# The closing stage of a hybrid mixer in a new order, with two attention products abreast, pairs written out on TensorE and meta values over all rows

**Profile.** How to read it: one execution, slowest core, us unless ns; L and a number is a source line. 1 busy time by engine, 2 the same in 40 slices (tenths; PEclk the granted TensorE clock), 3 DMA queues, 4 the chain that set the end, 5 groups by cost and what they waited for, 6 DMA issues and landing times.

```text
span 2054.2 us, 31036 instructions
## 1 busy us (share of the span) xinstructions
PE 1986.9 (97%) x11878; PEld 1703.5 (83%) x11878; DVE 1058.5 (52%) x1616; ACT 737.5 (36%) x1159; POOL 64.2 (3%) x112
## 2 busy tenths in 40 slices
PE   7999998999999999999999999999998989999998
PEld 6777766788887888878899998999888879999886
DVE  4666666566525355552535545555655454444433
ACT  4333332333224232331435454555533233323222
POOL 2000000000002000000100000000000010000000
PEclk8999998999999999999999999999999999999999
DMA  5322222222233232223232222222222313333331
GB/s 158 77 67 63 61 52 62 72 72 71 87 109 92 82 103 87 87 89 116 72 93 73 73 73 73 73 66 80 62 62 62 103 43 111 92 92 91 94 111 52
DMA packets 244005, 167.32 MB, mean 81 GB/s; under 512 B 5293, under 2 KB 231701, under 8 KB 243910
## 3 DMA queue, kind: packets, MB, share of 16 engines
q1 hardware_dynamic: 242224, 160.98, 27.4%
q10 hardware_dynamic: 1286, 4.23, 0.6%
q0 software_dynamic: 400, 0.72, 0.1%
HBM read 163.81 MB, written 2.10 MB: 81 GB/s over the span
## 4 chain that ended last, share of the span: by engine, by line
PE 77%; issue 18%; DVE 3%; ACT 1%; DMA 0%; POOL 0%; ACTq 0%; SPq 0%; POOLq 0%; DVEq 0%
PE pj L1626 9%; PE pj L1628 9%; PE pj L1627 9%; PE pj L1179 5%; PE pj L1180 5%; PE pj L1178 5%; PE zz L1179 2%; PE zz L1178 2%; PE zz L1180 2%; PE pj L1235 2%; PE zz L1235 2%; PE pj L1237 2%; PE pj L1236 2%; PE zz L1237 2%; PE zz L1236 2%
## 5 line engine op out<-in xcount | busy, mean ns | idle before, releaser
L1903 DVE TENSOR_TENSOR w_lo<-raw,w_hi 128x1024 fp32r<-128x1024 f32 x299 | 365.2, 1222 | 307.2 <-ACT w_hi L626 302.3
L626 ACT ACTIVATE w_hi<-raw 128x1024 fp32r<-128x1024 f32 x299 | 314.5, 1053 | 209.9 <-PE tr L1237 139.9
L1626 PE MATMUL pj<-x_hi,w_hi 128*128 128x258 f32 (+1 forms) x1280 | 367.8, 287 | 4.4 <-issue 4.4
L1628 PE MATMUL pj<-x_hi,w_lo 128*128 128x258 f32 (+1 forms) x1280 | 361.5, 282 | 0.0
L1627 PE MATMUL pj<-x_lo,w_hi 128*128 128x258 f32 (+1 forms) x1280 | 361.5, 282 | 0.0
L1178 PE MATMUL pj<-x_hi,w_hi 128*128 128x512 f32 x760 | 309.0, 407 | 1.7 <-ACT gate L695 1.7
L1179 PE MATMUL pj<-x_lo,w_hi 128*128 128x512 f32 x760 | 303.5, 399 | 0.0
L1180 PE MATMUL pj<-x_hi,w_lo 128*128 128x512 f32 x760 | 301.3, 396 | 0.0
L1626 PEld LDWEIGHTS pj<-x_hi,w_hi 128*128 128x128 f32 x1280 | 241.3, 189 | 8.8 <-issue 4.8
L1627 PEld LDWEIGHTS pj<-x_lo,w_hi 128*128 128x128 f32 x1280 | 241.8, 189 | 0.8
L1628 PEld LDWEIGHTS pj<-x_hi,w_lo 128*128 128x128 f32 x1280 | 241.9, 189 | 0.0
(11 more groups left out here) (566 smaller groups left out, 3523.0 us busy)
## 6 DMA issues: line engine op xcount, KB each, us to landing
raw<-in_l_w_in_dram SPq DMA_DIRECT2D x113, 512.0 KB, 4.0
raw<-in_w_in_dram SPq DMA_DIRECT2D x64, 512.0 KB, 4.1
raw<-in_w_up_gate_dram SPq DMA_DIRECT2D x44, 512.0 KB, 3.9
raw<-in_l_w_out_dram SPq DMA_DIRECT2D x32, 512.0 KB, 3.6
raw<-in_w_down_dram SPq DMA_DIRECT2D x22, 512.0 KB, 3.5
raw<-in_w_proj_conv_dram SPq DMA_DIRECT2D x8, 512.0 KB, 3.9
raw<-in_w_proj_attn_dram SPq DMA_DIRECT2D x8, 512.0 KB, 4.1
raw<-in_w_out_dram SPq DMA_DIRECT2D x8, 512.0 KB, 3.6
```

Source lines behind the costliest of these rows:

```text
L626: act.activation(w_hi[:, slot], raw[:, slot], ACT.Copy).then_inc(hi_done, 1)
L1626: pe.matmul(dst, w_hi[:, slot, k, :], hi[:, k, tok], start=(k == 0), stop=False)
L1628: ins = pe.matmul(dst, w_lo[:, slot, k, :], hi[:, k, tok], start=False, stop=(k == KD - 1))
L1903: dve.tensor_tensor(w_lo[:, slot], raw[:, slot], w_hi[:, slot].bitcast(F32), ALU.subtract).then_inc(lo_done, 1)
```

**Timings so far.**

| what | before |
|---|---|
| median of three runs | 2058.24 us |
| the profiled execution: time, span | 2056.02 us, 2054.2 us |
| TensorE matmul (PE) busy | 1986.9 us (97%) |
| VectorE (DVE) busy | 1058.5 us (52%) |
| ScalarE (ACT) busy | 737.5 us (36%) |
| mean granted TensorE clock | 0.985 |
| DMA | 167.32 MB, mean 81 GB/s |

**Computes.**

```python
def stick_breaking_attention(q, k, v):        # 16 heads of 64
    for q0, q1 in [(0, 16)] + [(s, s + 128) for s in range(16, 528, 128)]:
        z = einsum(q[q0:q1], k[:q1]) / 8
        causal = s_idx < t_idx
        log_beta = log_sigmoid(z)
        log_fail = where(causal, log_beta - z, 0)
        survive = cumsum(log_fail, reverse) - log_fail
        a = where(causal, exp(log_beta + survive), 0)
        o = a @ v[:q1]

def hybrid_mixer(xn, w_in, conv_w_mix, w_proj_conv, w_proj_attn, b_gate, w_out):
    b_c, c_c, h_c, q, k, v, g_conv, g_attn = split(xn @ w_in)
    branch_conv = (b_c * causal_dwconv_2(c_c * h_c, conv_w_mix)) @ w_proj_conv
    branch_attn = stick_breaking_attention(q, k, v) @ w_proj_attn
    merged = sigmoid(g_conv + b_gate[0]) * branch_conv + sigmoid(g_attn + b_gate[1]) * branch_attn
    return merged @ w_out
```

**Change tried.** On TensorE the loop over pairs is written out. Each closing branch has its own order on all three engines instead of sharing the pair's: the rests of the convolution's input (`rest_conv`) are taken inside the last running sum of the pair before, the last pair's scores are issued earlier or later among the eight tiles, and the attention output is rounded from tile 4 on (`ROUND_O`). The first two tiles of the attention branch go abreast, the first into `pj` and the second into `zz`, with the last pair's transposes and values between their items. The tiles of the meta tokens' values and weights (`s_vmp`, `s_aTm`), of 32 rows, become 128 rows with zeros in the others, so that this matmul goes over all 128 rows. VectorE writes out two of the pairs of its loop; ScalarE keeps its loop.

```diff
-        s_vmp = sb(w_, "s_vmp", [2 * NM, 2, P])
+        s_vmp = sb(w_, "s_vmp", [P, 2, P])
-        s_aTm = sb(w_, "s_aTm", [2 * NM, P])
+        s_aTm = sb(w_, "s_aTm", [P, P])
-        ROUND_O = ((), (), (), (), (), (0, 1), (2, 3), (4, 5, 6))
+        ROUND_O = ((), (), (), (), (0, 1, 2, 3), (4, 5), (6,), ())
...
 # ScalarE
-            pair(NP, 0, "conv")
-            weights(NP - 1, NT - 1)
+            branch(0)
+            meta_logs()
+            weights(p - 1, NT - 1)
+            branch(1)
...
+            logs(p, 3, table=False)
+            branch(7)
+            split(A_0 + AHEAD)
+            weights(p, NT - 1)
             round_o(KD - 1)
...
 # TensorE
-            with pe.Fori(0, NP // 2 - 1) as i:
-                pair(i * 2 + 2, 0)
-                pair(i * 2 + 3, 1)
-            pair(NP, 0, "conv")
+            for p in range(2, NP):
+                pair(p, p % 2)
+            p = NP - 1
+            branch(0)
+            meta_queries(0)
+            branch(1)
+            pair_scores(p, 0, 1)
+            pe.wait_ge(MX["meta_step"], META_STEP["weights"])
+            turn_pair(p - 1, NT - 1)
+            branch(2)
+            pair_values(p - 1, NT - 1, 0)
+            meta_queries(2)
+            pair_scores(p, 1, 1)
+            turn_pair(p, 0)
+            branch(3)
+            meta_queries(3)
+            pair_values(p, 0, 1)
+            branch(4)
+            pair_scores(p, 2, 1)
+            pe.wait_ge(MX["meta_step"], META_STEP["out"])
+            turn_pair(p, 1)
+            branch(5)
+            pair_values(p, 1, 1)
+            branch(6)
+            pair_scores(p, 3, 1)
+            turn_pair(p, 2)
+            branch(7)
+            pair_values(p, 2, 1)
+            def items(n, dst, ks, half_done=None):
+                slot, _ = weight_slot(n, 0, 0)
+                pe.wait_ge(lo_done, n + NSLOT + 1)
+                for k in ks:
+                    pe.wait_ge(MX["alo"], k + 1)
+                    for hf in range(2):
+                        to, tok = dst[:, hf, 0:HN], slice(hf * HN, (hf + 1) * HN)
+                        pe.matmul(to, w_hi[:, slot, k, :], a_hi[:, k, tok], start=(k == 0), stop=False,
+                                  skip_group_check=True)
...
+            pe.wait_ge(MX["pc"], 2 * KD)
+            items(A_0, pj, range(KD - 1))
+            pe.wait_ge(MX["w"], NP * NT)
+            items(A_0 + 1, zz, range(1))
+            turn_pair(p, NT - 1)
+            items(A_0 + 1, zz, range(1, 3))
+            pair_values(p, NT - 1, 1)
+            items(A_0 + 1, zz, range(3, KD - 1))
+            items(A_0, pj, range(KD - 1, KD), MX["half"])
+            items(A_0 + 1, zz, range(KD - 1, KD), MX["half"])
...
 # VectorE
-                dve.tensor_copy(s_aTm[:], aux[0:2 * NM, 0, 512 - P:512])
+                dve.tensor_copy(s_aTm[0:2 * NM, :], aux[0:2 * NM, 0, 512 - P:512])
...
+                    elif t == 7 and last:
+                        weights(p - 1, NT - 1, middle=rest_conv, late=lambda: branch_gates(0))
...
+            branch_half(7, 0)
+            weights(p, NT - 1, middle=lambda: branch_half(7, 1))
+            split(A_0 + AHEAD)
+            copy_turned(p, NT - 1)
+            copy_o(p)
             rest_o(KD - 1)
```

More of the change, by code:

```diff
@@ L950, in _, with logs @@
             round_row(2, 2)
-            def logs(pr, d):
+            def logs(pr, d, table=True):
                 n, j = (d + 1) * P, pr * NT + d
-                if d in (0, NT - 1):
+                if table and d in (0, NT - 1):
                     act.preload_act_table_set("natural_log_exp_and_others")
@@ L1021, in first_four, with pair @@
                         split(P_0 + NSLOT + t)
-            def pair(p, par, kind="in", prev=True, prev2=True, first=False):
+            def pair(p, par, prev=True, prev2=True, first=False):
                 for t in range(8):
@@ L1031, in pair @@
                         logs(p - 1, t // 2)
[L1032 to L1038, removed]
+                    split(P_0 + t + AHEAD, p, 8)
+                    if t < 5:
+                        act.wait_ge(MX["half"], p * 8 + (t + 1))
+                        take(t, p, par, 0, not prev2)
                     if t == 0 and prev2:
@@ L1042, in pair @@
                         weights(p - 1, t // 2 - 1)
-                    if kind == "in" and t > 5:
+                    if t > 5:
                         act.wait_ge(MX["half"], p * 8 + (t + 1))
                         take(t, p, par, 0, not prev2)
-                    if kind == "in" and t != 5:
+                    if t != 5:
                         finished(P_0 + t, p, 8)
                         take(t, p, par, 1, not prev2)
[L1049 to L1061, removed]
             pair(0, 0, prev=False, prev2=False, first=True)
@@ L1074, in _, with branch, meta_logs, round_many @@
                 act.activation(c_hi[:, k, :], yc[:, k, :], ACT.Copy).then_inc(MX["ychi"], 1)
-            pair(NP, 0, "conv")
-            weights(NP - 1, NT - 1)
+            def branch(t):
+                split(C_0 + t + AHEAD)
+            def meta_logs():
+                act.preload_act_table_set("natural_log_exp_and_others")
+                act.wait_ge(MX["meta_step"], META_STEP["scores"])
+                act.wait_ge(MX["probsT"], (NP - 1) * NT - 1)
+                mz = aux[0:MA, 0, 0:HS * NM]
+                link(act.activation(s_me[:], mz, ACT.Abs))
+                link(act.activation(s_me[:], s_me[:], ACT.Exp, scale=-1.0))
+                act.activation(s_me[:], s_me[:], ACT.Ln, bias=1.0).then_inc(MX["meta_step"], 1)
+            def round_many(t):
+                for k in ROUND_O[t]:
+                    round_o(k)
+            p = NP - 1
[3 more added lines that the diff above has]
+            branch(1)
+            act.wait_ge(MX["meta_step"], META_STEP["weights"])
+            act.activation(s_me[:], s_me[:], ACT.Exp).then_inc(MX["meta_step"], 1)
+            logs(p, 0, table=False)
+            branch(2)
+            weights(p, 0)
+            logs(p, 1)
+            branch(3)
+            branch(4)
+            weights(p, 1)
+            round_many(4)
+            logs(p, 2)
+            branch(5)
+            round_many(5)
+            branch(6)
+            weights(p, 2)
+            round_many(6)
+            logs(p, 3, table=False)
+            branch(7)
+            split(A_0 + AHEAD)
+            weights(p, NT - 1)
             round_o(KD - 1)
             for f in range(KD):
-                split(A_0 + f + AHEAD)
+                if f:
+                    split(A_0 + f + AHEAD)
                 act.wait_ge(MX["pa"], 3 * f + 3)
@@ L1694, in first_four, with pair @@
                             turn_row(2, 3)
-            def pair(p, par, kind="in", prev=True, prev2=True, first=False):
+            def pair(p, par, prev=True, prev2=True, first=False):
                 for t in range(8):
                     def free(hf):
[L1699 to L1704, removed]
+                        if first and t == NSLOT:
                             pe.wait_ge(MX["qk"[hf]], 2)
@@ L1726, in pair @@
                             first_four(turn_v)
-                    elif kind == "in":
+                    else:
                         at, width = (0, FN) if t in (1, 2) else (A0, HN)
@@ L1730, in pair @@
                                middle=turn_v if t == 3 else None)
[L1731 to L1734, removed]
                     if t % 2 == 0:
@@ L1741, in pair @@
                             if t == 4:
-                                pe.wait_ge(*((MX["vtok"], p + 1) if kind == "in" else (MX["meta_step"], META_STEP["out"])))
+                                pe.wait_ge(MX["vtok"], p + 1)
                             turn_pair(p - 1, t // 2 - 1)
@@ L1780, in _ @@
             pair(1, 1, prev2=False)
-            with pe.Fori(0, NP // 2 - 1) as i:
-                pair(i * 2 + 2, 0)
-                pair(i * 2 + 3, 1)
-            pair(NP, 0, "conv")
[L1786 to L1795, removed]
-                def free(hf):
-                    if f:
+            for p in range(2, NP):
+                pair(p, p % 2)
@@ new lines, in branch @@
+            def branch(t):
+                def free(hf):
+                    if t:
+                        pe.wait_ge(MX["pc"], 2 * t - 1 + hf)
+                    else:
+                        pe.wait_ge(MX["g"], 4 * NP - 1 + hf)
+                ready = None if t else (lambda k: pe.wait_ge(MX["yclo"], k + 1))
+                halves(C_0 + t, 0, 0, MX["half"], c_hi, c_lo, 0, HN, free, ready=ready)
+            p = NP - 1
+            branch(0)
+            meta_queries(0)
+            branch(1)
@@ new lines, in _ @@
+            branch(5)
+            pair_values(p, 1, 1)
+            branch(6)
+            pair_scores(p, 3, 1)
[11 more added lines that the diff above has]
+                                  skip_group_check=True)
+                        pe.matmul(to, w_hi[:, slot, k, :], a_lo[:, k, tok], start=False, stop=False,
```

(96 more changed lines are left out.)

**Outcome.** Change in run time: -1.3%.

The kernel after takes 2031.86 us (median of four runs, 2028.63 to 2033.34) against 2057.07 us before: 25.2 us less, a ratio of 0.9873 with a 95% interval from 0.9861 to 0.9885. The profiled execution took 2030.55 us, its span is 2028.8 us.

A forecast was written before the change was run, and what follows sets the result against it. TensorE was taken to bound the kernel where the change acts. Savings of 4.4, 8 and 13 us were summed to about 25 us, giving a forecast of 2033 us, range 2024 to 2045.

The forecast's parts named there:

- The loop over pairs: TensorE's loop of three rounds: writing it out removes two stops at the jumps back, 4.4 us in all.
- The matmul of the meta values: In the pairs: over all rows, two instructions take 0.15 to 0.2 us, not 0.41; about 8 us saved.
- The new order of the branches: Closing branches: gives back two thirds of nearly 20 us of waits and half clock, 13 us.
- The rests of the convolution's input: Closing branches: these begin some 3.5 us earlier, inside the running sum; part of the 13 us.
- The covers: Closing branches: two tiles of seven ready items cover the last pair's running sum and values, just long enough; no separate size.
- The strongest way to the other side: Branches: VectorE's strict order delays each gate, eight tiles lose about 2 us each, ending near 2064 us; chance 0.06 for slower.

**Why the prediction was right in its sum, and which term was wrong.**

The main cause of the 25.2 us is the new order of the closing branches. Alone, with the loop and the 32-row tiles left as before, it took 2042.3 us against 2057.5, 15.2 us less (12 to 19). It works by keeping TensorE fed: in the profiled executions stops of 12.6 us became 2.7, and the time lost to a lowered clock 1.7 us in place of 8.4, which is 16.6 us together.

- The loop over pairs, forecast at 4.4 us for its two jumps back. Right: TensorE stood still at them for 2.0 and 2.5 us, and written out alone the loop gave 4.1 us (2053.4 against 2057.5; 2.7 to 6.6) with that wait gone.
- The matmul of the meta values, forecast at 8 us for going over all rows: this is the step that failed in its size. The prediction took the matmul's 0.41 us in the chain of waits for the price of going to 32 rows and back, and expected 0.15 to 0.2 over all rows. The chain shows 0.42 us after the change too. The way in was not a matter of rows: it is 0.59 us from the first product with the values to the meta matmul in both kernels. Only the way back became shorter, from 0.41 to 0.25 us until the next tile's matmul starts and by 0.03 us at the one behind, so 0.19 us times 32, about 6 us by the timeline. Measured by itself, with all else as before, this part gave 4.1 us (2.1 to 6.0). The Trainium skill, TensorEngine Tiling (Array Packing), section Key Properties, says that a change of tiling mode drains TensorE. The trace agrees for the way back: the next tile's weights began to load 0.42 us behind those of the meta matmul before, and 0.22 us behind them after. By that rule the way in would also be a change of mode, from 64 columns to 128, in both kernels, and its 0.59 us stayed.
- The new order of the branches, forecast at 13 us, two thirds of nearly 20 us of stops and lowered clock. The mechanism held and the size was low: 15.2 us alone, and by the trace 16.6 of 21.0 us (12.6 of stops and 8.4 of clock), nearly four fifths. The prediction had left out a fifth stop, of 0.9 us, and gave VectorE's chain of sums, gates and splits more than it took.
- The rests of the convolution's input, taken inside the running sum and said to begin some 3.5 us sooner: the stop for them fell from 4.3 to 0.9 us, by 3.4. With the rests put back behind the running sum the kernel took 2036.7 us, 4.8 more than the 2031.9 after, though the intervals overlap, and 10 us behind the stop ran at a granted clock of 0.72.
- The covers, which are the ready items of two tiles of the attention branch that TensorE works on while the last pair's running sum and values are finished, were said to be just long enough. They were: the last running sum, the copies and the last attention rest stop TensorE nowhere. With the second product no longer abreast two stops of 1.5 and 2.3 us returned and the kernel took 2035.1 us. The price of going abreast shows behind the third tile of that branch: ahead of the fourth TensorE waits 1.8 us for the third tile's gate. VectorE comes to it only behind the gates of both products, which end together, and two splits of weights, before the second of which VectorE itself waits 1.65 us for ScalarE's rounding of them. With the second product behind the first this wait is gone.
- The strongest way to the other side was that VectorE's strict order makes every one of the eight gates late by about 2 us: one gate was, by 1.8 us.

So the forecast of 2033 us met 2031.9 in part by luck: a term that was about 2 to 4 us too large and one that was 2 us too small stood in one sum. The parts measured one by one make 23.4 us; the 1.8 us that are missing are within what the three intervals leave open, and no run tells whether the parts help each other.

**What to carry to other kernels.**

Price a stop of TensorE by the stop and by the granted clock of the stretch behind it: here 9.9 us of stops fewer came with nearly 7 us less lost to the clock. Take the second part as a risk and not as a fixed price, since the same stop of 1.8 us lost 1.7 us of clock in one run and none in two others. Read what a small matmul costs from the starts of the matmuls around it, not from its own length in the chain of waits, and ask which of its two changes of shape the edit takes away. When two products run abreast to cover a chain, look at the tiles right behind them, as the ends of both have to be cleared at once.

**What the runs showed of the hardware that was not expected.**

The price of a loop's jump changes from one execution to the next. In the kernel before the clock stayed at 1.00 around both jumps (a stop of 2.5 us between 1170 and 1260 us, one of 2.0 us between 1290 and 1420). In the run of the kernel before with only the meta tiles made 128 rows, whose jumps are the same, it fell behind both. The stretches around its two jumps (length, busy time of TensorE, granted clock, DMA share, GB/s):

```profile
1234.00:1237.00 3.00, 0.87 (x7) 0.98 0.58 162
1237.00:1240.00 3.00, 3.00 (x16) 0.50 0.04 12
1240.00:1243.00 3.00, 3.00 (x25) 0.95 0.56 163
...
1356.00:1359.00 3.00, 2.92 (x14) 0.56 0.04 10
1359.00:1362.00 3.00, 3.00 (x24) 0.87 0.59 172
```

With a stop of 2.3 us and then 16 matmuls in 3 us where 25 or more are usual, the first jump cost 2.3 + 1.6 us. 0.50 is 1.2 of 2.4 GHz. The Trainium skill, TensorE: Matmul & The Clock Gate, section What's actually happening, has the gate at these two rates and none between. The trace agrees: in this run matmuls start 0.21 to 0.22 us apart from 1237 to 1240 us and 0.12 us apart from 1240.4 us on. A value such as 0.72 then belongs to a stretch that holds some of each.

The stop of 1.8 us for a gate varies in the same way. In the kernel after the clock is 1.00 from 1546 to 1580 us, around and behind it, and it is 1.00 too in the run with the rests put back. In the run with the new order alone it fell behind that stop, for a loss of 1.7 us:

```profile
1563.00:1566.00 3.00, 3.00 (x17) 0.54 0.39 138
1566.00:1569.00 3.00, 3.00 (x24) 0.89 0.40 96
```

The clock also fell once without a stop. In the kernel after it is 0.76 from 1497 to 1504 us, with TensorE busy for all 7.00 us. Just ahead lie the meta queries' values, sixteen matmuls of four columns each, here in the chain that ended last (start, length):

```profile
1495.76 1.88 PE oa L1792 x16
```

They are busy time in the profile, but hardly work. That they are the cause is not shown, and they do not bring the clock down each time: with the rests put back behind the running sum, and with the new order alone, the same sixteen matmuls ran with the clock at 1.00 around and behind them. The second of these (the sixteen start at 1507.55 us):

```profile
1507.00:1516.00 9.00, 9.00 (x76) 1.00 0.41 117
```
